# Two RMS norms whose per-token factor is applied behind the gemm instead of ahead of it

## The chip, the core and the metric

The kernel runs on one core of a Trainium2 chip. The metric is the device time of one execution in microseconds, as the median of several runs. TensorE (PE) does the matmuls, VectorE (DVE), ScalarE (ACT) and GpSimd (POOL) the rest, and SyncE (SP) issues the DMAs. Each engine works through its own queue in order; between engines there are only semaphores, which the program waits for.

## What is computed

Two transformer blocks on 512 tokens of width 1024, all in float32. The first block has a state-space branch, a stick-breaking attention branch, a gated merge and a feed-forward part; the second has a gated linear attention layer (GLA) and a forgetting attention layer (Fox), each followed by a gated per-layer embedding (PLE). The parts that matter here are the two norms that feed a gemm:

```python
def rmsnorm(x, g):
    y = x * lax.rsqrt(jnp.mean(x * x, axis=-1, keepdims=True) + EPS)
    return y * g
# norm 1, feed-forward part
hid = jax.nn.relu(rmsnorm(h, norm_mlp) @ w_ff1)
h = h + (hid * hid) @ w_ff2
# norm 4, Fox layer
proj = rms_norm(h, norm_mixer[1]) @ fox_w_in
q, k, v, g, f_logit = split(proj)
log_f = log_sigmoid(f_logit + b_f)
qh, kh = rms_norm(heads(q), q_gain), rms_norm(heads(k), k_gain)
o = fox_attention(qh, kh, heads(v), cumsum(log_f))
h = h + (o * silu(g)) @ fox_w_out
```

The factor `rsqrt(...)` is one number per token; the gain `g` is one number per channel.

## The kernel before

All activations lie with channels on the 128 partitions and the 512 tokens along the row; a tensor of width 1024 is eight chunks of 128x512. `h` is the residual stream. Each gemm operand is split in two parts, `hi` (rounded to the format of the fast matmul) and `lo` (the rest), and each product is three matmuls, hi*hi, lo*hi and hi*lo (`three`, lines 498 to 500). The weights stream in as 105 units of 128x2048; for each unit SyncE starts a DMA into `wraw`, ScalarE copies it to `whi` (`split_hi`, line 1044) and VectorE writes the difference to `wlo` (`split_lo`, line 1596), which counts `lo_done`; there are two slots.

A norm (number j) goes like this: ScalarE squares each chunk of `h` (`square`, line 1065), GpSimd adds six of the chunk squares and VectorE the last (line 374), TensorE sums over the partitions (`norm_sums`, line 562), VectorE computes the root in twelve small steps (line 1625 and lines 1604 to 1615), TensorE spreads the factor over the partitions into a PSUM bank (`norm_spread`, line 572), and then for each chunk VectorE writes `un` = h * gain * factor (line 1652), ScalarE `uhi`, VectorE `ulo` (line 1645). The gemm takes chunk k as soon as `u_ready` counts it.

Norm 1 stands between the `w_out` gemm (`residual`, line 1934, adds its result to `h`) and the feed-forward loop `ff`. Each pass of `ff` has two halves; a half takes two weight units of `w_ff1` (four 128x512 results), ScalarE's `relu`, VectorE's square, the split into `hdhi` and `hdlo`, and two units of `w_ff2` whose results VectorE adds to `h` (line 1960).

Norm 3 and the PLE gate gemm come after the GLA layer. Norm 4 stands between that gate (`ple_gate`, lines 2096 and 2098 add to `h`) and the Fox layer. `narrow_and_next` (line 528) then interleaves the 16-row gemm of the forget gate with half of the gemm for the first q and k; it begins with a wait for the weight split of both units. `fox_prepare` and `fox_log` turn the forget gate into a running sum: ScalarE takes Identity (with the bias), Abs, Exp and Ln, VectorE min, difference and scan. Each of the eight Fox pairs has two heads. `fox_evac` copies q and k out of PSUM, `fox_squares`, `fox_qk_sums` (line 915) and `fox_qk_norm` normalise them, `fox_qk_hi` and `fox_qk_lo` split them, `fox_v_evac` copies v and TensorE transposes it (line 921), `fox_g_evac` copies g. In the loop, pair i's attention and pair i+1's four gemms interleave on TensorE in this fixed order: scores 0 (lines 933 to 937), q gemm, transposes of the probabilities 0 (line 951), scores 1, k gemm, weighted values 0, transposes 1, `fox_qk_sums`, v gemm, weighted values 1, transposes of v, g gemm. VectorE finds row maxima (line 2164), normalises (line 2178) and splits the probabilities (`ptlo`, line 2186). Before the change the four copies of a pair (q, k, v, g) are ScalarE's, placed where their gemm has ended.

Of the kernel before, what the change touches and what calls it, by code (L numbers as in the profile page):

```python
# [25 lines left out]
P = 128  # L26
T = 512
# [94 lines left out]
def build(nc, wstream, xT, pT, vecs_d, cst_d, s5p_d, wa2_d, outT):  # L122
    ctx = ExitStack()
    with ctx:
# [96 lines left out]
        with scope() as s:  # L221
            rl = sb("rl", [P, 2, T], F32, s)
            hd = sb("hd", [P, 2, T], F32, s)
            hdhi = sb("hdhi", [P, 4, T], F32R, s)
            hdlo = sb("hdlo", [P, 4, T], F32R, s)
        with scope() as m:
            og = sb("og", [P, DC, T], F32, m)
# [58 lines left out]
        BOTH = 2  # L286
        N_CST = 10
# [30 lines left out]
        un_done, u_hi, u_ready = sem("norm_scaled"), sem("norm_hi"), sem("u_ready")  # L318
        gss_done, fln_done, fy_done = sem("gla_sums"), sem("fox_norm_log"), sem("fox_norm_guess")
# [3 lines left out]
        s5_exp, s5_arg, s5_trig, s5_inv = sem("s5_exp"), sem("s5_arg"), sem("s5_trig"), sem("s5_inverse")  # L323
# [97 lines left out]
        def _(pool):  # L421
# [8 lines left out]
            def s5_powers():  # L430
# [14 lines left out]
                pool.wait_ge(s5_inv, 1)  # L445
# [49 lines left out]
        def _(pe):  # L495
# [8 lines left out]
            def gemm(n, slot, blocks, cols, hi, lo, by_k=False, k_wait=None, part=None):  # L504
# [12 lines left out]
                if by_k:  # L517
                    for k in range(blocks[0][2]):
                        if k_wait is not None:
                            k_wait(k)  # L520
                        for b in blocks:
                            step(b, k)
                else:
# [4 lines left out]
            def narrow_and_next(n, j):  # L528
# [253 lines left out]
            def ff(i):  # L782
                for q in range(2):
# [214 lines left out]
            norm_sums(1)  # L998
            norm_spread(1)
            with nc.tensor.Fori(0, FFB // 2 - 1) as i:  # L1000
                ff(i)
# [37 lines left out]
        def _(act):  # L1039
# [1389 lines left out]
```

## Time and profile before

| | us |
|---|---|
| median of 3 runs | 1553.38 (1552.86 to 1556.38) |
| the profiled execution's own time | 1558.66 |
| its span, from the first to the last instruction | 1556.9 |
| TensorE busy in it | 1433.3 (92%) |
| VectorE busy | 949.2 (61%) |
| ScalarE busy | 712.2 (46%) |
| GpSimd busy | 81.8 (5%) |
| mean granted TensorE clock | 0.963 of full speed |

The profile is one execution taken by the hardware profiler. Times in it are microseconds from the start of the span. A row of the timeline gives start, duration, engine, line, operation, the names of output and inputs, and in brackets how long the engine had been idle before and whose result ended that. Matmuls overlap, so that a duration is longer than the distance between two starts. Full clock is 2.4 GHz (1.00 in the rows), the lower level is 1.2 GHz (0.50).

### The profile page before, as it was taken

The page shows a single profiled execution, that of the slowest core. Times are in us where ns is not written, and L with a number is a line of the kernel's source. Part 1 is how long each engine was busy: PE and PEld are TensorE (multiplying, and loading weights), DVE is VectorE, ACT ScalarE, POOL GpSimd, SP SyncE. Part 2 cuts the span into 40 slices and gives each one's busy share as a digit, 9 for nine tenths or more (in the row PEclk, how much of TensorE's full clock was granted, in tenths as well). Part 3 has the DMA queues.
Part 4 walks back from the last instruction along what each step waited for, and adds up shares of the span by engine and source line. Part 5 has one row for each costly group of instructions (what it writes and reads, how often), then busy time and mean ns, then how long its engine had stood idle before and what let it go on. Part 6 is the DMA issues. An engine that isn't in the chain of part 4 may idle for free.

```text
span 1556.9 us, 18015 instructions
## 1 busy us (share of the span) xinstructions
PE 1433.3 (92%) x6912; PEld 1193.2 (77%) x6912; DVE 949.2 (61%) x1324; ACT 712.2 (46%) x940; POOL 81.8 (5%) x81
## 2 busy tenths in 40 slices
PE   4798889999989999999979999999789999996996
PEld 3687777788868888888868898787667777775875
DVE  6798776444354444444479676536776667777365
ACT  4577767332232222222246443334375666556251
POOL 3000000000200000000020000031100000000202
PEclk9999999999989999999989999999799999996998
DMA  5111011322212322222321122223121111111211
GB/s 188 55 54 55 1 55 54 109 90 99 98 65 81 108 84 104 90 99 81 108 82 55 54 85 76 96 81 109 55 81 54 54 54 54 54 54 68 81 55 54
DMA packets 19237, 118.16 MB, mean 76 GB/s; under 512 B 2400, under 2 KB 3680, under 8 KB 5616
## 3 DMA queue, kind: packets, MB, share of 16 engines
q1 hardware_dynamic: 18896, 116.38, 20.9%
q0 software_dynamic: 288, 1.05, 0.2%
q8 instruction: 37, 0.61, 0.2%
q14 instruction: 16, 0.13, 0.0%
HBM read 115.32 MB, written 2.10 MB: 75 GB/s over the span
## 4 chain that ended last, share of the span: by engine, by line
PE 68%; DVE 16%; ACT 11%; issue 5%; DVEq 0%; DMA 0%; ACTq 0%
PE ps L498 21%; PE ps L499 20%; PE ps L500 20%; DVE wlo L1596 1%; PE ps L681 1%; ACT whi L1044 1%; PE ps L951 1%; ACT fq L1044 1%; ACT fka L1044 1%; PE ps L562 1%; DVE att L1841 1%; DVE nmax L2164 1%; DVE acc L374 1%; ACT pthi L1044 1%; ACT att L1163 1%
## 5 line engine op out<-in xcount | busy, mean ns | idle before, releaser
L498 PE MATMUL ps<-uhi,whi 128*128 128x512 f32 x1168 | 469.2, 402 | 12.7 <-DVE ulo L1645 5.9
L499 PE MATMUL ps<-ulo,whi 128*128 128x512 f32 x1168 | 460.0, 394 | 0.0
L500 PE MATMUL ps<-uhi,wlo 128*128 128x512 f32 x1168 | 459.6, 393 | 0.0
L1596 DVE TENSOR_TENSOR wlo<-wraw,whi 128x2048 fp32r<-128x2048 f32 x105 | 240.2, 2290 | 109.8 <-ACT whi L1044 108.3
L1044 ACT ACTIVATE whi<-wraw 128x2048 fp32r<-128x2048 f32 x105 | 200.3, 1908 | 189.2 <-PE ps L500 189.0
L498 PEld LDWEIGHTS ps<-uhi,whi 128*128 128x128 f32 x1168 | 222.7, 191 | 66.5 <-issue 16.3
L500 PEld LDWEIGHTS ps<-uhi,wlo 128*128 128x128 f32 x1168 | 222.4, 190 | 47.8
L499 PEld LDWEIGHTS ps<-ulo,whi 128*128 128x128 f32 x1168 | 223.0, 191 | 45.9 <-issue 1.9
L498 PE MATMUL ps<-hdhi,whi 128*128 128x512 f32 x256 | 101.3, 396 | 0.0
L499 PE MATMUL ps<-hdlo,whi 128*128 128x512 f32 x256 | 101.3, 396 | 0.0
L500 PE MATMUL ps<-hdhi,wlo 128*128 128x512 f32 x256 | 101.2, 396 | 0.0
L1960 DVE TENSOR_TENSOR h<-ps,h 128x512 f32<-128x512 f32 x64 | 44.1, 690 | 54.7 <-PE ps L500 54.5
L1952 DVE TENSOR_TENSOR hd<-rl 128x512 f32<-128x512 f32 x32 | 22.0, 690 | 86.3 <-ACT rl L1287 86.3
L1287 ACT ACTIVATE rl<-ps 128x512 f32<-128x512 f32 x32 | 19.2, 599 | 118.0 <-PE ps L500 117.3
L2186 DVE TENSOR_TENSOR ptlo<-ps,pthi 128x1280 fp32r<-128x1280 f32 x16 | 23.9, 1491 | 63.8 <-ACT pthi L1044 63.8
L500 PEld LDWEIGHTS ps<-hdhi,wlo 128*128 128x128 f32 x256 | 48.1, 188 | 11.7
L499 PEld LDWEIGHTS ps<-hdlo,whi 128*128 128x128 f32 x256 | 48.1, 188 | 11.6
L498 PEld LDWEIGHTS ps<-hdhi,whi 128*128 128x128 f32 x256 | 48.1, 188 | 11.6
L1934 DVE TENSOR_TENSOR h<-ps,h 128x512 f32<-128x512 f32 x24 | 16.6, 691 | 65.0 <-PE ps L500 65.0
L1044 ACT ACTIVATE uhi<-un 128x512 fp32r<-128x512 f32 x48 | 30.1, 632 | 52.9 <-DVE un L1652 52.5
L1065 ACT ACTIVATE sq<-h 128x512 f32<-128x512 f32 x56 | 33.2, 621 | 41.6 <-DVE h L1934 24.2
L1480 ACT ACTIVATE pr<-ps,nmax 128x512 f32<-128x512 f32 (+1 forms) x64 | 32.9, 527 | 39.6 <-DVE nmax L2164 39.6
(391 smaller groups left out, 2371.5 us busy)
## 6 DMA issues: line engine op xcount, KB each, us to landing
wraw<-wstream SPq DMA_DIRECT2D x105, 1024.0 KB, 4.7
h<-xT SPq DMA_DIRECT2D x4, 512.0 KB, 5.6
outT<-pp SPq DMA_DIRECT2D x8, 256.0 KB, 2.1
s5b<-s5p_d SPq DMA_DIRECT2D x1, 1024.0 KB, 11.8
pe_in<-pT POOLq DMA_DIRECT2D x2, 512.0 KB, 3.7
cst_in<-cst_d SPq DMA_DIRECT2D x5, 64.0 KB, 10.1
reset<-cst_d SPq DMA_DIRECT2D x1, 256.0 KB, 11.1
ones<-cst_d SPq DMA_DIRECT2D x1, 64.0 KB, 2.2
```

The costliest lines, as they stand in the source:

```text
L498: nc.tensor.matmul(out, lh, rh, start=start, stop=False, skip_group_check=True)
L499: nc.tensor.matmul(out, lh, rl_, start=False, stop=False, skip_group_check=True)
L500: mm = nc.tensor.matmul(out, ll, rh, start=False, stop=stop, skip_group_check=True)
L1044: return A(out, in_, ACT.Copy, scale=scale)
L1065: A(sq[:, c % 2, :], h[:, c, :], ACT.Square).then_inc(sq_done, 1)
L1287: A(rl[:, m % 2, :], ps[:, a + m, :], ACT.Relu).then_inc(rl_done, 1)
L1480: e = A(pr[:, at], zf[:, at], ACT.Exp, bias=nmax[:, col], accum_out=rsum[:, col])
L1596: V.tensor_tensor(wlo[:, slot, :], wraw[:, slot, :], whi[:, slot, :], ALU.subtract).then_inc(lo_done, 1)
L1934: V.tensor_tensor(h[:, m, :], ps[:, banks[b] + k, :], h[:, m, :], ALU.add).then_inc(h_added, 1)
L1952: V.tensor_tensor(hd[:, m % 2, :], rl[:, m % 2, :], rl[:, m % 2, :], ALU.mult).then_inc(hd_done, 1)
L1960: V.tensor_tensor(h[:, m, :], ps[:, bank, :], h[:, m, :], ALU.add).then_inc(h_added, 1)
L2186: V.tensor_tensor(ptlo[:, :], tf, pthi[:, :], ALU.subtract).then_inc(pt_ready, 1)
```

## The change

Norm 1 and norm 4 no longer write `un`. While the residual adds run, ScalarE writes `uhi` as h * gain (`gained_hi`) and VectorE the rest as `ulo` (`gained_lo`); the gemm works on these. The sums are issued on TensorE inside the gemm, after the sixth of eight k steps, and the spread behind it. ScalarE keeps the spread factor in SBUF (`keep_rms`). Behind the gemm VectorE multiplies with it: for norm 1 in one operation with the maximum of `relu`, and ScalarE squares; for norm 4 in the copies of the forget gate, q, k, v and g, which so move from ScalarE to VectorE. The PLE gate gemm ahead of norm 4 gets operand buffers of its own (`u3hi`, `u3lo`), since `uhi` and `ulo` are now written while it runs. The first pass of `ff` is taken out of its loop. `gemm` takes the blocks of the `ff1` units one after the other, except in the first unit. On TensorE the first v gemm moves ahead of `fox_qk_sums(0)`. The cut diff:

```diff
@@ TensorE
                     gemm_part(n + 1, k // 2, k % 2)
+                    if j == 4 and k == 5:
+                        norm_sums(j)
...
-            def ff(i):
+            def ff(i, first=False):
...
-                    first = u_wait(1)
-                    pe.wait_ge(h_added, at - 4)
-                    gemm(n, s, two(a), 256, uhi, ulo, True, first)
+                    if first and q == 0:
+                        pe.wait_ge(h_added, 6)
+                        gemm(n, s, two(a), 256, uhi, ulo, True, u_wait(1), k_then=lambda k: norm_sums(1) if k == 5 else None)
+                        norm_spread(1)
+                        pe.wait_ge(h_added, 8)
+                    else:
+                        pe.wait_ge(h_added, at - 4)
+                        gemm(n, s, two(a), 256, uhi, ulo)
...
-            norm_sums(4)
+            pe.wait_ge(sg_done, 7)
+            narrow_and_next(U_F, 4)
             norm_spread(4)
-            narrow_and_next(U_F, 4)
             for k in range(DC // 2, DC):
                 for b in range(2):
                     gemm_part(U_FOX, k, b)
+            pe.wait_ge(qk_copy, 1)
+            gemm(U_FOX + 1, (U_FOX + 1) % 2, one(0), 256, uhi, ulo)
             fox_qk_sums(0)
             pe.wait_ge(qk_copy, 2)
-            gemm(U_FOX + 1, (U_FOX + 1) % 2, two(0), 256, uhi, ulo)
+            gemm(U_FOX + 1, (U_FOX + 1) % 2, one(1), 256, uhi, ulo)
             fox_transpose_values(0)
@@ ScalarE
+            def gained_hi(j, gain, c):
+
+                act.wait_ge(h_added, H_BASE[j] + c + 1)
+                A(uhi[:, c, :], h[:, c, :], ACT.Identity, scale=vec(gain, c)).then_inc(u_hi, 1)
+
+            def keep_rms(j, k, dst):
+
+                act.wait_ge(bc_done, j + 1 + (j > BOTH))
+                copy(dst[:, :], ps[:, SS_BANK[j], :]).then_inc(rms_kept, 1)
...
+                    if gain is not None:
+                        gained_hi(j, gain, 2 * k)
+                        gained_hi(j, gain, 2 * k + 1)
                     square(j, 2 * k)
                     square(j, 2 * k + 1)
...
-                    relu(0)
-                    relu(1)
-                    split_hi(None, n % 2, turn + (n + 2) // 2, base + 2)
+                    square_hid(0)
+                    square_hid(1)
                     hid_hi(0)
                     hid_hi(1)
-                    relu(2)
-                    relu(3)
+                    split_hi(None, n % 2, turn + (n + 2) // 2, base + 2)
+                    square_hid(2)
+                    square_hid(3)
                     split_hi(None, (n + 1) % 2, turn + (n + 3) // 2, base + 4)
                     hid_hi(2)
                     hid_hi(3)
...
+                    if layer == 0:
+                        for k in range(2):
+                            gained_hi(4, "norm_mixer1", 2 * b + k)
                     if b < 3:
                         split_static(n + b + 2)
...
-                act.wait_ge(block_done, DONE[U_F + 1])
-                own.do(A(fl[:, 0, :], ps[0:16, 2, :], ACT.Identity, bias=vecs[0:16, VEC["fox_b_f"]:VEC["fox_b_f"] + 1]))
+                split_static(U_F + 2)
+                act.wait_ge(f_scaled, 1)
+                own.do(A(fl[:, 0, :], fl[:, 0, :], ACT.Identity, bias=vecs[0:16, VEC["fox_b_f"]:VEC["fox_b_f"] + 1]))
                 own.sync()
                 A(fl[:, 1, :], fl[:, 0, :], ACT.Abs).then_inc(f_evac, 1)
-                split_static(U_F + 2)
...
-            norm(4)
+            keep_rms(4, 1, rms_fox)
             fox_prepare()
-            fox_evac(0, 0)
-            fox_evac(0, 1)
+            fox_log()
             fox_squares(0)
-            fox_log()
@@ VectorE
+            def gained_lo(j, gain, c):
+
+                dve.wait_ge(u_hi, 8 * j + c + 1)
+                V.scalar_tensor_tensor(ulo[:, c, :], h[:, c, :], vec(gain, c), uhi[:, c, :], ALU.mult,
+                                       ALU.subtract).then_inc(u_ready, 1)
...
+                    def relu(m):
+                        dve.wait_ge(block_done, base + (m + 1))
                         if m >= 2:
-                            dve.wait_ge(hd_ready, hid + (m - 1))
-                        V.tensor_tensor(hd[:, m % 2, :], rl[:, m % 2, :], rl[:, m % 2, :], ALU.mult).then_inc(hd_done, 1)
+                            dve.wait_ge(hd_done, hid + (m - 1))
+                        V.scalar_tensor_tensor(rl[:, m % 2, :], ps[:, a + m, :], 0.0, rms_ff[:, :], ALU.max,
+                                               ALU.mult).then_inc(rl_done, 1)
...
+                split_static(U_F + 2)
+                dve.wait_ge(rms_kept, 2)
+                dve.wait_ge(block_done, DONE[U_F + 1])
+                V.tensor_tensor(fl[:, 0, :], ps[0:16, 2, :], rms_fox[0:16, :], ALU.mult).then_inc(f_scaled, 1)
                 dve.wait_ge(f_evac, 1)
                 step(V.tensor_scalar(fl[:, 2, :], fl[:, 0, :], 0.0, None, ALU.min))
-                split_static(U_F + 2)
                 dve.wait_ge(f_ln_done, 1)
...
+            def fox_evac(i, k):
+
+                dve.wait_ge(block_done, i * 4 + (DONE[U_FOX] + 1 + k))
+                V.tensor_tensor(qk[:, k, :], ps[:, k, :], rms_fox[:, :], ALU.mult).then_inc(qk_copy, 1)
+
+            def fox_v_evac(i):
+                dve.wait_ge(block_done, i * 4 + (DONE[U_FOX] + 3))
+                V.tensor_tensor(fvT[:, :], ps[:, 0, :], rms_fox[:, :], ALU.mult).then_inc(fvT_ready, 1)
...
                 row_max(0)
                 fox_bias(i, 1)
+                fox_g_evac(i)
                 normalise(0)
+                if not last:
+                    fox_evac(i + 1, 0)
                 probs_lo(0)
                 row_max(1)
                 normalise(1)
+                if not last:
+                    fox_evac(i + 1, 1)
...
                     fox_bias(i + 1, 0)
                     fox_qk_norm(i + 1)
+                    fox_v_evac(i + 1)
                     split_lo(i * 2 + (U_FOX + 4), U_FOX % 2)
                     fox_qk_lo(i + 1)
...
-            norm(4, "norm_mixer1", [U_PLE0 + 6])
+            norm_rms(4, [U_PLE0 + 6])
             fox_prepare()
+            fox_evac(0, 0)
+            fox_evac(0, 1)
             fox_qk_norm(0)
             fox_bias_lo()
             fox_bias(0, 0)
             fox_qk_lo(0)
             split_static(U_FOX + 2)
+            fox_v_evac(0)
             fox_values_lo(0)
             split_static(U_FOX + 3)
```

## Rows read from the trace of the kernel before

**Rows 1.** The page, part 1: engine, busy us, share of the span, instructions.
```profile
PE 1433.3 (92%) x6912; PEld 1193.2 (77%) x6912; DVE 949.2 (61%) x1324; ACT 712.2 (46%) x940; POOL 81.8 (5%) x81
```

**Rows 2.** The page, part 5: busy and mean ns of one, idle before.
```profile
L1960 DVE TENSOR_TENSOR h<-ps,h 128x512 f32<-128x512 f32 x64 | 44.1, 690 | 54.7 <-PE ps L500 54.5
```

**Rows 3.** Timeline of TensorE at norm 1: start, duration, line, operation.
```profile
431.44 0.40 PE L500 MATMUL ps<-mhi,wlo 128*128 128x512 f32 x1
434.01 1.86 PE L562 MATMUL ps<-ones,acc 128*128 128x1 f32 x8 [2.17 <-DVE acc L374]
438.30 2.07 PE L572 MATMUL ps<-ident,rstd 128*128 128x128 f32 x8 [2.43 <-DVE rstd L1606]
442.69 0.77 PE L498 MATMUL ps<-uhi,whi 128*128 128x512 f32 x1 [2.32 <-DVE ulo L1645]
...
455.21 0.39 PE L498 MATMUL ps<-uhi,whi 128*128 128x512 f32 x1
...
466.77 0.40 PE L498 MATMUL ps<-hdhi,whi 128*128 128x512 f32 x1
```

**Rows 4.** Single microseconds: busy PE, PEld, DVE, ACT, POOL; granted clock; DMA; GB/s.
```profile
443.00:444.00 1.00, 1.00 (x3) 0.81 (x3) 0.96 (x3) 0.63 (x1) 0.00 (x0) 0.50 1.00 426
...
1134.00:1135.00 1.00, 0.08 (x1) 0.08 (x1) 0.00 (x0) 0.98 (x2) 0.00 (x0) 1.00 0.48 197
...
1151.00:1152.00 1.00, 1.00 (x5) 0.99 (x5) 1.00 (x1) 0.10 (x1) 0.00 (x0) 0.50 0.00 0
```

**Rows 5.** Timeline of TensorE at norm 3, sums and spread inside a gemm.
```profile
1046.51 0.95 PE L562 MATMUL ps<-ones,acc 128*128 128x1 f32 x8
...
1051.59 1.05 PE L572 MATMUL ps<-ident,rstd 128*128 128x128 f32 x8
```

**Rows 6.** Timeline at norm 4: last residual add, weight split, start of the gemm.
```profile
1101.96 1.64 DVE L2098 TENSOR_TENSOR h<-h,sg 128x512 f32<-128x512 f32 x1
...
1104.17 1.89 ACT L1044 ACTIVATE whi<-wraw 128x2048 fp32r<-128x2048 f32 x1
...
1109.20 2.29 DVE L1596 TENSOR_TENSOR wlo<-wraw,whi 128x2048 fp32r<-128x2048 f32 x1
...
1113.68 0.77 PE L498 MATMUL ps<-uhi,whi 128*128 128x512 f32 x1 [2.27 <-issue]
```

**Rows 7.** Timeline of the Fox prologue: ScalarE, VectorE and TensorE.
```profile
1130.23 1.28 ACT L1428 ACT_TABLE_LOAD   x1
1131.53 0.63 ACT L1428 ACTIVATE fl<-fl 16x512 f32<-16x512 f32 x1
...
1134.92 1.98 PE L915 MATMUL ps<-qksq,headones 128*128 128x512 f32 x4 [1.77 <-ACT qksq L1445]
...
1137.65 1.21 DVE L2122 TENSOR_TENSOR_SCAN fl<-biases,fl 16x512 f32<-16x512 f32 x1
1139.37 1.23 DVE L2131 TENSOR_SCALAR f_half<-ps 128x1024 f32<-128x1024 f32 x1 [0.51 <-ACT f_t L1450]
...
1150.51 2.29 DVE L1596 TENSOR_TENSOR wlo<-wraw,whi 128x2048 fp32r<-128x2048 f32 x1
...
1150.75 1.12 PE L921 MATMUL ps<-ident,fvT 128*128 128x128 f32 x4 [2.92 <-ACT fvT L1044]
```

**Rows 8.** Timeline of one Fox pair's end and the next one's start.
```profile
1182.31 0.62 PE L921 MATMUL ps<-ident,fvT 128*128 128x128 f32 x4
1182.88 0.75 DVE L2135 SCALAR_TENSOR_TENSOR qk<-qk,vecs,f_y 128x512 f32<-128x512 f32 x1
1188.24 0.39 PE L933 MATMUL ps<-fka,fq 128*128 128x512 f32 x1
1189.29 1.92 ACT L1044 ACTIVATE whi<-wraw 128x2048 fp32r<-128x2048 f32 x1
1193.45 1.68 DVE L2164 TENSOR_REDUCE nmax<-ps 128x1 f32<-128x512 f32 x4
...
1196.79 0.66 PE L951 MATMUL ps<-ident,pr 128*128 128x128 f32 x4 [1.18 <-DVE pr L2178]
```

More of the change, by code:

```diff
@@ L502, in three, with gemm @@
                     mm.then_inc(done, 1)
-            def gemm(n, slot, blocks, cols, hi, lo, by_k=False, k_wait=None, part=None):
+            def gemm(n, slot, blocks, cols, hi, lo, by_k=False, k_wait=None, part=None, k_then=None):
                 pe.wait_ge(lo_done, n + 1)
@@ L522, in gemm @@
                             step(b, k)
+                        if k_then is not None:
+                            k_then(k)
                 else:
@@ L905, in ple_gate @@
                         pe.wait_ge(sg_done, 8 * layer + 2 * (b - 1))
-                    gemm(n + b, (n + b) % 2, two(2 * (b % 2)), 256, uhi, ulo, b == 0, u_wait(j) if b == 0 else None)
+                    gemm(n + b, (n + b) % 2, two(2 * (b % 2)), 256, hi, lo, b == 0, u_wait(j) if b == 0 else None)
             TB = 5
@@ L997, in _ @@
             merge()
[L998 to L1000 removed]
+            ff(0, True)
+            with nc.tensor.Fori(1, FFB // 2 - 1) as i:
                 ff(i)
@@ L1263, in merge, with split_squares @@
                 sums_hi(n + 12, 6)
-                split_squares(U_OUT, 1)
-            def split_squares(n, j, between=None):
+                split_squares(U_OUT, 1, gain="norm_mlp")
+            def split_squares(n, j, between=None, gain=None):
                 for k in range(4):
@@ L1436, in fox_bias_hi @@
                 copy(nchi[:, :], fl[:, 2, :]).then_inc(f_exp, 1)
-            def fox_evac(i, k):
-                act.wait_ge(block_done, i * 4 + (DONE[U_FOX] + 1 + k))
-                copy(qk[:, k, :], ps[:, k, :]).then_inc(qk_copy, 1)
             def fox_squares(i):
@@ L1495, in fox @@
                 exps(0)
-                if not last:
-                    fox_evac(i + 1, 0)
-                else:
+                if last:
                     act.wait_ge(g_copy, FOX_PAIRS)
@@ L1540, in _ @@
             merge()
-            norm(1)
-            with nc.scalar.Fori(0, FFB // 2 - 1) as i:
+            keep_rms(1, 0, rms_ff)
+            ff(0)
+            with nc.scalar.Fori(1, FFB // 2 - 1) as i:
                 ff(i)
@@ L1618, in rsqrt, with norm_rms @@
                 newton(y, half, tmp, out, done)
-            def norm_scale(j, between=()):
+            def norm_rms(j, between=()):
                 if j not in (0, BOTH):
                     norm_chunk_sum(dve, V, j, DC - 1)
+                for n in between:
+                    split_static(n)
                 dve.wait_ge(ss_done, j + 1)
@@ L1637, in norm_scale, with norm @@
                 return ps[:, SS_BANK[j], :]
-            def norm(j, gain, between=()):
+            def gained_lo(j, gain, c):
+                dve.wait_ge(u_hi, 8 * j + c + 1)
+                V.scalar_tensor_tensor(ulo[:, c, :], h[:, c, :], vec(gain, c), uhi[:, c, :], ALU.mult,
+                                       ALU.subtract).then_inc(u_ready, 1)
+            def norm(j, gain, between=(), uh=uhi, ul=ulo):
                 scale = norm_scale(j, between)
@@ L1925, in merge, with residual @@
                 up(n + 12, 6, 0)
-                residual(U_OUT, (4, 6, 0, 2))
-            def residual(n, banks, between=None):
+                residual(U_OUT, (4, 6, 0, 2), gain=(1, "norm_mlp"))
+            def residual(n, banks, between=None, gain=None):
                 for b in range(4):
@@ L1936, in residual @@
                         split_static(n + b + 2)
+                    if gain is not None:
+                        gained_lo(*gain, 2 * b)
+                        gained_lo(*gain, 2 * b + 1)
                     if b == 1 and between is not None:
@@ L1960, in add @@
                         V.tensor_tensor(h[:, m, :], ps[:, bank, :], h[:, m, :], ALU.add).then_inc(h_added, 1)
-                    square(0)
-                    square(1)
+                    relu(0)
+                    relu(1)
                     lo(0)
@@ L1966, in ff @@
                     split_lo(n + 2, s)
-                    square(2)
-                    square(3)
+                    relu(2)
+                    relu(3)
                     lo(2)
@@ L2234, in _ @@
             merge()
-            norm(1, "norm_mlp", [U_OUT + 5])
-            with nc.vector.Fori(0, FFB // 2 - 1) as i:
+            norm_rms(1, [U_OUT + 5])
+            dve.wait_ge(rms_kept, 1)
+            ff(0)
+            with nc.vector.Fori(1, FFB // 2 - 1) as i:
                 ff(i)
```

53 lines of the change are left out of this document (29 added, 24 removed).

## The prediction

> **What bounds the kernel now.** I read the page's first part, then TensorE's idle stretches (the waits by engine, then the timeline of each stretch), then the queues of VectorE and ScalarE beside them. TensorE is busy 92% of the span [rows 1], so time is lost or won where TensorE waits. At norm 1 (the MLP's) TensorE ends the `w_out` gemm at 431.84, sums the squares at 434.01, waits 2.43 for the root, spreads the factor at 438.30 and starts the first `ff1` gemm at 442.69, at half clock [rows 3, 4]. Norm 4 (Fox) has the same shape: the gemm starts at 1113.68 [rows 6]. Behind norm 4 TensorE waits twice more, 1.77 and 2.92 us [rows 7]. In the steady Fox pair it waits only 1.18 before the probability transposes, and gets V just in time [rows 8]. What counts is therefore who feeds TensorE in each of three stretches, not busy shares.
>
> **Norm 1: minus 11.3 us.** Removed are the wait for sums, root and spread ahead of the gemm, eight `un` and the slow clock behind them. Added per chunk: a scaled copy `gained_hi` on ScalarE and `gained_lo` on VectorE, beside the residual gemm; for chunks 0 to 5 they have gemm time to spare, so I cost them at nothing (without that cover each would cost about 0.7, the row of a 128x512 VectorE operation [rows 2]). TensorE goes on at 431.67. Full-clock matmuls start 0.227 apart (51 starts from 455.21 to 466.77 [rows 3]), so 36 of them bring k=5 to its end at 439.8. By then the last chunk is long squared and summed: its residual add ends at 432.6 (0.69 after the gemm's 431.84 [rows 2, 3]), behind it stand `gained_hi` and two squares on ScalarE, 0.63 each like the Exp of [rows 7], and two chunk sums, one on GpSimd, whose price I take as twice VectorE's 0.69 (bounds once and three times): 436.6. Inside a running stream of matmuls sums and spread take 0.95 and 1.05 [rows 5] instead of 1.86 and 2.07 [rows 3]. The root's 2.43 lies beside the twelve matmuls of k=6,7 (2.7). So two units of 96 matmuls end at 431.67 + 96 x 0.227 + 2.0 = 455.5 instead of 466.77. Bounds: 10.8 to 12.
>
> The feed-forward loop only swaps engines: `relu` (a PSUM read, 0.7 like the residual add) goes to VectorE and `square` to ScalarE. For the last pair of hidden chunks: relu 0.7, square 0.65, weight copy 1.9 (ahead of `hid_hi` in ScalarE's queue), `hid_hi` 0.65, `lo` 0.7 make 4.6 after the block's end [rows 2, 6, 7], while the third k step of `ff2` starts 24 x 0.227 = 5.4 after it. Price nothing, with 0.8 to spare.
>
> **Norm 4 and the Fox prologue: plus 11.5 us.** TensorE may not start the narrow gemm before `lo_done` counts the unit behind it too. That unit's ScalarE copy is queued behind the new `gained_hi` and two squares. In the trace the last residual add took 1.64 instead of 0.69 and ended at 1103.60 [rows 2, 6]; with the square now behind `gained_hi` it should end at 1102.9 (between 1102.65 and 1103.6). Then `gained_hi` and two squares 1.8 (three times about 0.6), copy 1.9, `wlo` 2.3 [rows 6]: the gemm starts at 1108.9, not 1113.68. So far a gain of 4.8, and it is given back:
> - 36 matmuls plus the slow clock's 2.3 (the norm 1 gemm of 48 took 13.2 instead of 10.9 [rows 3, 4]) lead to 1119.4, sums to 1120.2, the root to 1122.6, k=6,7 and the spread to 1123.7. TensorE then has 24 matmuls left and is done at 1129.2.
> - Now it waits for `qk_copy`, the scaled copy of q. This stands on VectorE behind all of `fox_prepare`, with its wait for the logarithm: kept factor 1124.4, `whi` 1.9 and `wlo` 2.3 of the next unit 1128.6, product 0.7, Identity and Abs 0.65 each, table load 1.28 and Exp 0.63, a second load and Ln 2.0, difference 0.7, scan 1.21 [rows 7]: 1136.5, and the copy 0.7: 1137.2. TensorE idles 8.0 us. Before, ScalarE copied q straight after Exp.
> - V's gemm now comes ahead of `fox_qk_sums`: 5.4 plus 2.3 for a slow clock: 1145.0; the sums 1.98 [rows 7]: 1146.9; Ln about 1.2 (estimated from the scan's row), and `f_half` at 1148.1 instead of 1139.37.
> - From `f_half` to the end of the `wlo` behind `fox_qk_lo` took 13.4 us (1139.37 to 1152.80 [rows 7]), and VectorE's order there is kept. So 1161.5; then only V's copy, moved here from ScalarE, 0.7. The transposes of V start at 1162.2 instead of 1150.75: plus 11.5. `fox_g_evac(0)` adds 0.7 before the first probabilities, but K's gemm, started at half clock, ends as late. The bounds are 8 (no slow clock in either place) and 14 (slow stretches half as long again).
>
> On two table loads the trace and a rule differ. In the row, the load takes 1.28 and Exp starts 0.02 after its end [rows 7]. The Trainium skill (ScalarE: Activation LUTs, What ACT_TABLE_LOAD costs) puts 2.66 us on a switch of table sets, its drain included; by that the forecast would be 1569.1 instead of 1566.3. I go by the row.
>
> **The Fox loop: plus 12.7 us.** Four copies of a pair move from ScalarE to VectorE. Three are covered: q's and k's stand where VectorE waited for `pthi`, and g's delays the first probabilities by 0.72, but ScalarE, rid of its own g copy, starts the second weight copy right at the gemm's end (1188.4, where the scores take over) instead of 1189.29 [rows 8], which brings row maxima forward by 0.85. Sum: the transposes at 1196.79 would come 0.13 earlier after the g gemm's end than now, minus 0.13 per pair; in the last pair minus 0.4. If that cover fails, g costs 0.7 a pair. The fourth, V's, isn't covered. TensorE asks for V's transposes at 1182.31; ScalarE had copied V as soon as its gemm ended. On VectorE the copy stands behind `fox_qk_norm`, whose last operation runs from 1182.88 to 1183.63 [rows 8]: copy until 1184.3, TensorE idles 2.0 us. Queued behind this are the g gemm, the second weight split and the next pair's row maxima, so nothing absorbs it: seven times 2.0 less 6 x 0.13 and 0.4 is 12.7. Bounds: 10.5 (stall 1.7) to 16 (g's cover fails too).
>
> **Sum.** -11.3 + 11.5 + 12.7 = +12.9. The profiled run took 1558.66 (its span 1556.9 and 1.8 around it) and would take 1571.6; on the median of the runs shown, 1553.38, which is 5.3 lower, it is 1566.3. The likeliest case's own range, from the bounds of the three terms, is 1560 to 1573. About 0.2% (3.1 us) is what a measurement of this kernel can tell from no change.
>
> **Rivals.**
> - *The clock falls in each pair.* After a gap of 1.77 the granted clock stayed at 1.00, after 2.92 it was at 0.50 [rows 4, 7]; the new gap of 2.0 lies between, nearer to the first. A slow stretch cost 2.3 at norm 1: seven make 16, and 1582; a few of them, 1571 to 1576. Chance 0.17.
> - *The feed-forward hand-over is late.* It decides when the chain of 4.6 grows past 5.4; 1 us late in each of 8 half passes is 8 us, 1574. Chance 0.05.
> - *The sums don't run beside the gemm*, because GpSimd's chunk sums end after k=5: TensorE waits there, some 3 us of norm 1's gain go, 1569. Against it: 439.8 stands against 436.6. Chance 0.05.
> - *V is copied in time in the loop*, the prologue as above: -11.3 + 11.5 - 1 = -0.8, 1552.6, no change. It decides when the copy ends before 1182.31. Chance 0.08.
> - *Faster: VectorE's queue runs ahead.* ScalarE, with four copies of about 0.6 less per pair, hands over sooner, so that q's copy follows its gemm and V's is done when asked for. It decides when `fox_qk_norm` ends 2.0 earlier, before 1181.6. Then norm 1 keeps its 11.3, norm 4 brings the 4.8 of its earlier gemm less the sums and spread inside it and the slow clock, about 1, and the loop 1: 1540.1. For it: VectorE is busy 61% [rows 1], so it has room. Against it: the operations ahead of `fox_qk_norm` wait for TensorE's own transposes, which no ScalarE copy holds up. Chance 0.10.
>
> **How the numbers follow.** Forecast 0.55, rivals as given. Slower: 0.55 + 0.17 + 0.05 + 0.05 = 0.82; same 0.08; faster 0.10. The range goes from 1551 (V in time) to 1578 (most clock falls); left out are the faster case and the full seven falls.
>
> **What would show it.** Right: TensorE runs on without a gap at 431.8; the narrow gemm starts near 1108.9 less norm 1's 11.3; TensorE waits some 8 us for VectorE's q copy and some 10 for V's first copy; each Fox pair takes 1.9 longer, with a 2 us wait of the V transposes for `fvT`. Wrong: q's copy placed ahead of the logarithm in time, pairs as long as before, `ff2` waiting for `hdlo`, or a gap inside the first `ff1` gemm.

## The result and the profile after

| | before | after |
|---|---|---|
| median of 4 runs, us | 1554.88 (1552.86 to 1557.33) | 1571.16 (1570.60 to 1574.64) |
| ratio, 95% interval | | 1.0106 (1.0087 to 1.0125) |
| the profiled execution, us | 1558.66 | 1574.64 |
| its span, us | 1556.9 | 1572.9 |
| mean granted TensorE clock | 0.963 | 0.965 |

The change makes the kernel 16.3 us slower by the medians; the two profiled spans differ by 16.0. Both profiled executions took some 3.6 us more than the median of their kernel, so what one trace shows of the clock holds for that execution. Rows of a changed kernel carry the line numbers of its own file (`three` stands in lines 504 to 506 there). The first part of the page answers [rows 1]:

```profile
PE 1432.2 (91%) x6912; PEld 1190.7 (76%) x6912; DVE 967.5 (62%) x1341; ACT 696.8 (44%) x910; POOL 79.3 (5%) x81
```

TensorE does the same work in the same busy time. VectorE has 18.3 us more, ScalarE 15.4 less. Neither is near its limit, so busy shares do not explain 16 us. What does is the distance between the two traces, place by place (start of the named row, after less before):

| place on TensorE | before | after | shift |
|---|---|---|---|
| first `ff2` matmul behind norm 1 | 466.77 | 455.20 | -11.57 |
| end of the PLE gate gemm, ahead of norm 4 | 1100.56 | 1090.90 | -9.66 |
| first transposes of V | 1150.75 | 1151.93 | +1.18 |
| transposes of the first probabilities, pair 1 | 1160.50 | 1161.79 | +1.29 |
| the same, pair 8 | 1414.54 | 1433.04 | +18.50 |
| end of the span | 1556.9 | 1572.9 | +16.0 |

**Norm 1** pays as forecast. The timeline of TensorE (start, duration, line, operation), which answers [rows 3]:

```profile
431.54 0.39 PE L504 MATMUL ps<-uhi,whi 128*128 128x512 f32 x1
...
439.73 0.95 PE L572 MATMUL ps<-ones,acc 128*128 128x1 f32 x8
440.54 0.48 PE L504 MATMUL ps<-uhi,whi 128*128 128x512 f32 x1
...
443.39 1.05 PE L582 MATMUL ps<-ident,rstd 128*128 128x128 f32 x8
444.20 0.48 PE L504 MATMUL ps<-uhi,whi 128*128 128x512 f32 x1
...
455.20 0.40 PE L504 MATMUL ps<-hdhi,whi 128*128 128x512 f32 x1
```

No row has a bracket: the `ff1` gemm follows `w_out` without a wait, the sums and the spread stand inside it, and no matmul runs at half clock.

**The Fox prologue** answers [rows 6, 7]. TensorE, then ScalarE and VectorE in the order of time:

```profile
1090.50 0.40 PE L506 MATMUL ps<-u3hi,wlo 128*128 128x512 f32 x1
1099.00 0.77 PE L504 MATMUL ps<-uhi,whi 128*128 128x512 f32 x1 [8.11 <-issue]
...
1127.61 0.80 PE L504 MATMUL ps<-uhi,whi 128*128 128x512 f32 x1 [7.93 <-DVE qk L2169]
...
1151.93 0.47 PE L937 MATMUL ps<-ident,fvT 128*128 128x128 f32 x1 [9.78 <-DVE fvT L2173]
```

```profile
1096.61 2.29 DVE L1611 TENSOR_TENSOR wlo<-wraw,whi 128x2048 fp32r<-128x2048 f32 x1 [0.17 <-ACT whi L1061]
...
1118.89 0.67 DVE L2154 TENSOR_TENSOR fl<-ps,rms_fox 16x512 f32<-16x512 f32 x1
1120.99 1.28 ACT L1464 ACT_TABLE_LOAD   x1
1122.29 0.63 ACT L1464 ACTIVATE fl<-fl 16x512 f32<-16x512 f32 x1
1122.93 1.28 ACT L1468 ACT_TABLE_LOAD   x1
...
1125.76 1.21 DVE L2159 TENSOR_TENSOR_SCAN fl<-biases,fl 16x512 f32<-16x512 f32 x1
1126.90 1.25 DVE L2169 TENSOR_TENSOR qk<-ps,rms_fox 128x512 f32<-128x512 f32 x2
...
1148.98 2.29 DVE L1611 TENSOR_TENSOR wlo<-wraw,whi 128x2048 fp32r<-128x2048 f32 x1
1151.19 0.68 DVE L2173 TENSOR_TENSOR fvT<-ps,rms_fox 128x512 f32<-128x512 f32 x1
```

The gemm behind norm 4 starts 8.1 after the gate gemm instead of 13.1, right behind the weight split `wlo` that it waits for (1096.61 + 2.29). Then TensorE waits 7.93 for the copy of q, which stands in VectorE's queue behind the whole chain of the forget gate (product, ScalarE's Exp and Ln with a table load each, scan), and 9.78 for the copy of V, which stands behind the next weight split. Both operands had been in PSUM for at least as long.

**The Fox loop** answers [rows 8]; one of the pairs:

```profile
1263.47 0.75 DVE L2185 SCALAR_TENSOR_TENSOR qk<-qk,vecs,f_y 128x512 f32<-128x512 f32 x1
1264.13 0.68 DVE L2173 TENSOR_TENSOR fvT<-ps,rms_fox 128x512 f32<-128x512 f32 x1
1264.87 0.33 PE L937 MATMUL ps<-ident,fvT 128*128 128x128 f32 x1 [1.81 <-DVE fvT L2173]
1271.06 1.92 ACT L1061 ACTIVATE whi<-wraw 128x2048 fp32r<-128x2048 f32 x1 [1.69 <-PE ps L506]
...
1279.15 0.33 PE L967 MATMUL ps<-ident,pr 128*128 128x128 f32 x1 [0.93 <-DVE pr L2228]
```

V's copy follows the q and k norm at once, and still TensorE has waited 1.81 for it. Pairs with no more than that take 38.08 (1241.07 to 1279.15) instead of 36.27. Three of seven take 39.64, because the clock falls behind this wait. Single microseconds of those three, and of a pair in which it did not fall (the columns are those of [rows 4]):

```profile
1186.00:1187.00 1.00, 1.00 (x5) 0.90 (x4) 1.00 (x1) 0.98 (x2) 0.00 (x0) 0.50 0.00 0
1227.00:1228.00 1.00, 1.00 (x4) 0.75 (x3) 0.97 (x2) 1.00 (x2) 0.00 (x0) 0.50 0.00 0
1381.00:1382.00 1.00, 1.00 (x4) 0.73 (x3) 0.94 (x3) 1.00 (x2) 0.00 (x0) 0.50 0.00 0
1266.00:1267.00 1.00, 1.00 (x6) 0.78 (x6) 1.00 (x1) 0.98 (x2) 0.00 (x0) 1.00 0.00 0
```

### The profile page after: what moved, and what is told of

It is laid out like the page before. It is cut to its first block, busy times and chain, and to the rows that moved or that the text cites. A ratio compares the mean times of both kernels' runs of the same rounds, so it can differ in the third digit from the quotient of the medians.

```text
span 1572.9 us, 17943 instructions
## 1 busy us (share of the span) xinstructions
PE 1432.2 (91%) x6912; PEld 1190.7 (76%) x6912; DVE 967.5 (62%) x1341; ACT 696.8 (44%) x910; POOL 79.3 (5%) x81
## 3 DMA queue, kind: packets, MB, share of 16 engines
q1 hardware_dynamic: 18896, 116.38, 20.7%
q0 software_dynamic: 288, 1.05, 0.2%
## 4 chain that ended last, share of the span: by engine, by line
PE 69%; DVE 16%; ACT 9%; issue 5%; DVEq 0%; DMA 0%; ACTq 0%
PE ps L504 21%; PE ps L506 21%; PE ps L505 21%; DVE wlo L1611 1%; PE ps L691 1%; ACT whi L1061 1%; PE ps L967 1%; DVE nmax L2214 1%; DVE att L1868 1%; ACT pthi L1061 1%; ACT att L1190 1%; DVE atlo L1872 1%; PE ps L572 1%; DVE acc L381 1%; ACT att L1188 1%
## 5 line engine op out<-in xcount | busy, mean ns | idle before, releaser
L504 PE MATMUL ps<-uhi,whi 128*128 128x512 f32 x1104 | 445.8, 404 | 23.1 <-issue 8.7
L505 PE MATMUL ps<-ulo,whi 128*128 128x512 f32 x1104 | 436.3, 395 | 0.0
L506 PE MATMUL ps<-uhi,wlo 128*128 128x512 f32 x1104 | 436.1, 395 | 0.0
L504 PEld LDWEIGHTS ps<-uhi,whi 128*128 128x128 f32 x1104 | 211.5, 192 | 72.6 <-issue 18.2
L506 PEld LDWEIGHTS ps<-uhi,wlo 128*128 128x128 f32 x1104 | 211.1, 191 | 45.9
L505 PEld LDWEIGHTS ps<-ulo,whi 128*128 128x128 f32 x1104 | 211.7, 192 | 44.1 <-issue 1.9
L1319 ACT ACTIVATE hd<-rl 128x512 f32<-128x512 f32 x32 | 20.2, 632 | 117.1 <-DVE rl L1982 117.1
L1982 DVE SCALAR_TENSOR_TENSOR rl<-ps,rms_ff 128x512 f32<-128x512 f32 x32 | 22.0, 690 | 72.4 <-PE ps L506 70.4
L2236 DVE TENSOR_TENSOR ptlo<-ps,pthi 128x1280 fp32r<-128x1280 f32 x16 | 23.9, 1492 | 46.6 <-ACT pthi L1061 46.6
L381 POOL TENSOR_TENSOR acc<-acc,sq 128x512 f32<-128x512 f32 x25 | 44.4, 1777 | 94.8 <-ACT sq L1082 93.2
```

Source lines behind the costliest of these rows:

```text
L381: eng.tensor_tensor(acc[:, :], sq[:, 0, :] if c == 1 else acc[:, :], sq[:, c % 2, :], ALU.add).then_inc(acc_done, 1)
L504: nc.tensor.matmul(out, lh, rh, start=start, stop=False, skip_group_check=True)
L505: nc.tensor.matmul(out, lh, rl_, start=False, stop=False, skip_group_check=True)
L506: mm = nc.tensor.matmul(out, ll, rh, start=False, stop=stop, skip_group_check=True)
L1319: A(hd[:, m % 2, :], rl[:, m % 2, :], ACT.Square).then_inc(hd_done, 1)
L1982: V.scalar_tensor_tensor(rl[:, m % 2, :], ps[:, a + m, :], 0.0, rms_ff[:, :], ALU.max, ALU.mult).then_inc(rl_done, 1)
```

## The experiments

The theory: norm 1's half is a pure gain; the loss sits in the Fox stage, in the places that the copies of q, V and g have in VectorE's queue. Rivals: the halves act on each other; VectorE simply has too much work for a pair; TensorE's new order (V's gemm ahead of the sums) is to blame; or the clock, not the waits.

| run | median, us | ratio to before (95%) |
|---|---|---|
| n1_only | 1545.63 | 0.9941 (0.9922 to 0.9961) |
| n4_only | 1584.80 | 1.0192 (1.0176 to 1.0207) |
| pro_q | 1561.22 | 1.0044 (1.0030 to 1.0058) |
| pro_v | 1568.50 | 1.0087 (1.0066 to 1.0109) |
| loop_v | 1567.38 | 1.0076 (1.0056 to 1.0097) |
| loop_vg | 1559.11 | 1.0025 (1.0015 to 1.0034) |
| loop_late | 1600.40 | 1.0290 (1.0273 to 1.0307) |
| fox_all | 1548.30 | 0.9941 (0.9918 to 0.9964) |
| fox_best | 1536.78 | 0.9873 (0.9856 to 0.9889) |
| n1_swap | 1531.83 | 0.9846 (0.9825 to 0.9867) |
| fox_last | 1530.96 | 0.9847 (0.9831 to 0.9863) |

Kernels that are the same up to there start the narrow gemm behind norm 4 between 1094.40 (pro_q) and 1099.00 (the changed kernel). So single profiles are compared by stretches that begin there, not by their ends.

### The two halves alone: n1_only, n4_only

```diff
-            keep_rms(4, 1, rms_fox)
+            norm(4)
...
-            norm_rms(4, [U_PLE0 + 6])
+            norm(4, "norm_mixer1", [U_PLE0 + 6])
```

n1_only takes back everything that belongs to norm 4 (gained copies, the gate gemm's own operand buffers, TensorE's order, the copies of q, k, v and g) and keeps norm 1; n4_only is the reverse.

> Norm 1 with the feed-forward loop alone has the change; norm 3, norm 4 and the Fox stage are as before. Theory (the whole loss sits in VectorE's queue in the Fox stage, norm 1 is a gain by itself): 1554.9 - 11.6 = 1543.3 (1541.5 to 1545). Rival (the moved relu and square, or later stages, give the 11.6 back when norm 4 is untouched): 1550 to 1556.

> The changed kernel with norm 1 and the feed-forward loop as before: norm 4 and the Fox stage alone. If the two halves are independent: 1571.2 + 11.6 = 1582.8, or by the runs of n1_only 1571.2 + 9.1 = 1580.3 (1579 to 1585). If norm 1's half had caused part of the loss further down: 1577 or less.

Measured: n1_only 9.1 under the kernel before (its interval allows 6.1 to 12.1; its profile has the first `ff2` matmul at 455.39, as the changed kernel has it at 455.20), n4_only 29.9 over it. n1_only lies 0.6 above the range expected for it, n4_only inside its own. The sum of the two, 20.8, stands against 16.3 for both together, each with an interval of 2.4 to 3.1 to either side. So the runs show no sign that norm 1's half loses anything further down; the loss is the Fox half's.

### The first copy of q: pro_q

```diff
                 V.tensor_tensor(fl[:, 0, :], ps[0:16, 2, :], rms_fox[0:16, :], ALU.mult).then_inc(f_scaled, 1)
+                fox_evac(0, 0)
+                fox_evac(0, 1)
...
             fox_prepare()
-            fox_evac(0, 0)
-            fox_evac(0, 1)
```

> The changed kernel, with the first copies of q and k on VectorE straight behind the product for the forget gate instead of behind the logarithm, difference and scan. Queue theory: q is copied at 1120.4 instead of 1127.6, the V gemm runs without a stop and at full clock to 1126.1, the squares follow Ln (1126.1), f_half starts at 1128.3 instead of 1137.85: 9.5 less, 1561.7. Rival (TensorE's new order, V's gemm ahead of the sums, with the slow clock, is what costs): 2 less, 1569.

Measured: 9.9 less. The timeline of TensorE in pro_q:

```profile
1094.40 0.77 PE L504 MATMUL ps<-uhi,whi 128*128 128x512 f32 x1 [8.11 <-issue]
...
1114.94 0.50 PE L504 MATMUL ps<-uhi,whi 128*128 128x512 f32 x1 [0.53 <-DVE qk L2171]
...
1120.69 0.70 PE L931 MATMUL ps<-qksq,headones 128*128 128x512 f32 x1
...
1137.95 0.48 PE L937 MATMUL ps<-ident,fvT 128*128 128x128 f32 x1 [9.81 <-DVE fvT L2175]
```

The wait for q falls from 7.93 to 0.53, the V gemm takes 5.7 instead of 7.3 and runs at full clock, and from the start of the narrow gemm to V's transposes it is 43.55 instead of 52.93. TensorE's new order is untouched, so the rival that puts the loss on it is out. The 9.81 behind it is left.

### The first copy of V: pro_v

```diff
+            fox_v_evac(0)
             fox_qk_norm(0)
...
             split_static(U_FOX + 2)
-            fox_v_evac(0)
             fox_values_lo(0)
```

> The changed kernel, with the first copy of V on VectorE ahead of the q and k norm instead of behind the weight split. The copy is then done before the g gemm ends. If the wait of 9.8 that the profile shows for it is worth its length: 1571.2 - 9.8 = 1561.4. Queue theory: the next in line holds: the scores wait for the split q and k until 1147.3, and the q gemm of the next pair for its weights until 1151.3 instead of starting at 1155.5; row maxima 3.6 earlier: 1567.6.

Measured: 2.7 less, not 9.8. TensorE in pro_v, and two single microseconds of its clock:

```profile
1140.39 0.27 PE L937 MATMUL ps<-ident,fvT 128*128 128x128 f32 x1
...
1149.74 0.80 PE L504 MATMUL ps<-uhi,whi 128*128 128x512 f32 x1 [0.45 <-DVE wlo L1611]
```

```profile
1145.00:1146.00 1.00, 0.17 (x1) 0.18 (x2) 0.73 (x2) 1.00 (x2) 0.00 (x0) 0.50 0.00 0
1150.00:1151.00 1.00, 1.00 (x3) 0.81 (x4) 1.00 (x2) 0.00 (x0) 0.00 (x0) 0.50 0.27 57
```

The transposes follow the g gemm without a wait, but behind them TensorE waits 4.84 for the split q and k and then for `wlo`. A wait of 9.78 was worth 2.7, for the next in line was late by most of the rest. And the clock, down in this wait, stays down over the next q gemm (7.4 instead of 5.7).

### V's copy in the loop: loop_v, loop_vg

loop_v gives `newton` a callback ahead of its last step, and the loop hands it V's copy; loop_vg also moves g's copy:

```diff
-                    fox_qk_norm(i + 1)
-                    fox_v_evac(i + 1)
+                    fox_qk_norm(i + 1, lambda: fox_v_evac(i + 1))
...
-                fox_g_evac(i)
                 normalise(0)
+                fox_g_evac(i)
```

> The changed kernel, with V's copy in the loop pulled up inside the q and k norm, ahead of the last step of its root (VectorE's work is the same, only its order differs). Queue theory: the seven stalls of 1.8 go, 12.6; if the falls of the clock in three pairs hang on these stalls, another 4.9: 1571.2 - 17.5 = 1553.7; if the falls have another cause, 1558.6. Rival (VectorE has too much work in a pair, four copies of 0.7 more): what stands behind the copy is late instead, and no more than 3 is won: 1568 or more.

Measured: 3.8 less, near the rival's number. The V stall did go, but something behind it was late instead, and three falls of the clock stayed. In loop_v, by time:

```profile
1257.81 0.69 DVE L2175 TENSOR_TENSOR fvT<-ps,rms_fox 128x512 f32<-128x512 f32 x1
1259.09 0.29 PE L937 MATMUL ps<-ident,fvT 128*128 128x128 f32 x1
1266.26 1.92 ACT L1061 ACTIVATE whi<-wraw 128x2048 fp32r<-128x2048 f32 x1
1273.02 0.69 DVE L2179 TENSOR_TENSOR gr<-ps,rms_fox 128x512 f32 x1
1274.36 0.43 PE L967 MATMUL ps<-ident,pr 128*128 128x128 f32 x1 [1.97 <-DVE pr L2230]
```

V's transposes have no bracket. But the wait for the probabilities grew from 0.93 to 1.97. The g gemm ends at 1265.18, and ScalarE starts the second weight copy 1.08 later, after its q, k and V splits; in the changed kernel the V stall had held the g gemm back so far that this copy began right at its end (1271.06 against 1271.02). With g's copy of 0.7 ahead of the normalising, the probabilities come 9.2 after the g gemm instead of 8.4 in the kernel before. So the V stall had hidden the price of the g copy.

> As loop_v (V's copy pulled up inside the q and k norm), and g's copy behind the first head's normalising instead of ahead of it. loop_v won only 3.8, since the probabilities, behind the copies of V and g on VectorE, came 1.97 late instead of 0.92. Theory now (the places of the V and g copies are the loop's whole loss, and the clock falls at stalls of 1.8 to 2): the V stall stays away, the wait for the probabilities falls to 1.36, a pair takes 36.5 and no pair has a clock fall: 1571.2 - 7 x 1.6 - 4.9 = 1555.1. Rival (VectorE has too much work for a pair): a third wait opens, 1562 or more.

Measured: 12.1 less than the changed kernel, 4 short of the forecast. The loop itself did what was expected:

```profile
1196.01 0.33 PE L967 MATMUL ps<-ident,pr 128*128 128x128 f32 x1 [1.36 <-DVE pr L2230]
...
1232.47 0.33 PE L967 MATMUL ps<-ident,pr 128*128 128x128 f32 x1 [1.37 <-DVE pr L2230]
```

A pair takes 36.46, the wait is 1.36, and the clock is 1.00 in all seven pairs. From the start of the narrow gemm to the last pair's first transposes it is 317.8 instead of 334.0: 16.3 less, for 16.1 expected. With VectorE's work unchanged, order alone did this, and "too much work" falls. Behind that row 2.7 is given back; fox_last shows where most of it arises.

### A longer stall: loop_late

```diff
-                    fox_v_evac(i + 1)
                     split_lo(i * 2 + (U_FOX + 4), U_FOX % 2)
+                    fox_v_evac(i + 1)
```

> The changed kernel, with V's copy in the loop one place later still, behind the weight split of 2.2. The wait for V grows from 1.8 to 4.05 in seven pairs. If a stall on this path costs its length: 7 x 2.25 = 15.7 more, 1586.9; if the clock now falls in every pair instead of three of seven, 4 x 1.6 more, 1593.3. Rival (the stall's length is absorbed behind, only the clock costs): 1571.2 + 6.4 = 1577.6.

Measured: 29.2 more than the changed kernel, above both. One pair:

```profile
1227.30 0.48 PE L937 MATMUL ps<-ident,fvT 128*128 128x128 f32 x1 [4.01 <-DVE fvT L2173]
...
1243.07 0.33 PE L967 MATMUL ps<-ident,pr 128*128 128x128 f32 x1 [0.93 <-DVE pr L2228]
```

The stall is 4.0 and costs its length, and the clock falls in all seven pairs. Where it is low for some 3.5 us a pair takes 41.7 (1201.34 to 1243.07), that is 38.08 + 2.2 + 1.4; where for some 7 us, as in three of the seven, up to 43.0. The forecast missed the longer lows. In this trace the seven pairs take 24.3 more than in the changed kernel's; the 29.2 is by the medians.

### All moves together: fox_all, fox_best, n1_swap, fox_last

> The changed kernel with loop_vg's two moves, pro_q's and pro_v's together. Queue theory: 1571.2 - 16.1 (loop_vg) - 9.9 (pro_q, measured 1561.2) - 3.6 (with q early, V's copy lets the first row maxima start at 1140.3 instead of 1143.9 in pro_q's time) = 1541.6. Rival (the four share one cost, or the norm 4 part loses by itself): 1550 or more.

Measured 1548.3, 6.7 over the forecast. Of that 4 are loop_vg's own miss. Of the 3.6 for V only 1.7 came: from the end of the gate gemm to the first probabilities it is 59.9, in pro_q 61.5, because the next q gemm again runs at half clock, 8.3 instead of 5.7. So with the copies well placed the Fox prologue is as long as before the change (59.9), though its gemm starts 5.0 sooner. TensorE's rows show what takes this back: the slow q gemm 2.6, the 72 matmuls up to q and k, now with the sums and the spread among them, 1.2 (20.7 instead of 19.5), and the waits 0.8 (0.53, 4.86 and 0.45 instead of 1.77, 2.92 and 0.40).

fox_best adds two moves. The second, row maxima ahead of the weight split, would do in the kernel before as well:

```diff
                         A(sg[:, m % 2, :], ps[:, 2 * (b % 2) + k, :], ACT.Sigmoid).then_inc(sg_done, 1)
                     if layer == 0:
+                        if b == 3:
+                            split_static(n + 5)
                         for k in range(2):
                             gained_hi(4, "norm_mixer1", 2 * b + k)
...
                 row_max(0)
+                split_lo(i * 2 + (U_FOX + 3), (U_FOX + 1) % 2)
                 fox_bias(i, 1)
...
-                    split_lo(i * 2 + (U_FOX + 5), (U_FOX + 1) % 2)
```

> fox_all and two more moves: VectorE takes the first head's row maxima ahead of the second weight split of the pair, and the split of the unit that the narrow gemm waits for goes ahead of the last two gained copies on ScalarE and VectorE. The row maxima then follow the scores at once, so that the wait of 1.36 for the probabilities goes: 7 x 1.4 = 9.5 less; the narrow gemm starts some 2.8 earlier: 1541.6 - 9.5 - 2.8 = 1529.3. If the weight split, now later, holds up the exponentials or the V gemm instead: 1538 or more.

Measured: 1536.8, 7.5 over the forecast, most of which is fox_all's own miss: from fox_all to here it is 11.5 less, 12.3 expected. The narrow gemm starts 4.86 after the gate gemm instead of 8.1, and a pair takes 35.2 with a wait for probabilities of 0.05.

> n1_only with one more move, the one that fox_best has too: VectorE takes the first head's row maxima ahead of the second weight split of the pair. Norm 4 and the copies of q, k, v and g are as in the kernel before. The move takes away the wait of 1.17 for the probabilities in each pair: 1545.6 - 7 x 1.17 = 1537.4. If norm 4's half of the change, even with its copies well placed, is worth nothing, this comes as near to fox_best (1536.8) as 1534 to 1540; if norm 4's half is worth the 5.0 by which its gemm starts earlier, 1541.5 or more.

Measured: 1531.8, less than forecast and below fox_best, without norm 4's half. By the traces the row maxima's move took 8.1 off n1_only's seven pairs, as forecast, and 3.1 off what stands behind them; the medians differ by 13.8, of which no trace shows the rest. Its pairs have the same 35.2; its last stretch, from the last pair's first transposes to the end, takes 138.0, that of fox_best 143.2. Most of the difference arises here (TensorE's first weighted values of the last pair, in n1_swap, fox_best and then fox_last):

```profile
1400.07 0.50 PE L504 MATMUL ps<-pthi,fvhi 128*128 128x512 f32 x1 [0.27 <-DVE ptlo L2230]
```

```profile
1400.97 0.80 PE L504 MATMUL ps<-pthi,fvhi 128*128 128x512 f32 x1 [3.87 <-DVE ptlo L2245]
```

```profile
1399.38 0.49 PE L504 MATMUL ps<-pthi,fvhi 128*128 128x512 f32 x1 [0.97 <-DVE ptlo L2245]
```

In the last pair ScalarE's eight Silu stand ahead of the copy of the probabilities and wait for g. In fox_best ScalarE idles 2.7 for that copy of g, which loop_vg had moved behind the normalising. fox_last puts it back for the last pair alone:

```diff
                 row_max(0)
+                if last:
+                    fox_g_evac(i)
...
                 normalise(0)
-                fox_g_evac(i)
+                if not last:
+                    fox_g_evac(i)
```

> fox_best, with g's copy in the last pair straight behind the row maxima instead of behind the normalising. There ScalarE's eight Silu wait for g, and in loop_vg and fox_best they start only when g is copied, so that TensorE waits 3.5 and 3.9 for the weighted values instead of 1.7. If this is where the last pair gave time back: that wait falls from 3.87 to about 1.7 or less, 1536.8 - 2.5 = 1534.3. If the two Fox stages are then equal, norm 4's half is worth as much as n1_swap's old form: within 3 of 1531.8. Rival (the longer last stretch has another cause): 1536 to 1538, the wait as long.

Measured: 1530.96, level with n1_swap (0.9847 and 0.9846). The wait falls from 3.87 to 0.97, as forecast; the time falls by 5.8, or by 4.0 if each is taken by its ratio to the kernel before, more than the 2.5 forecast. So the late copy of g cost 2.9. Behind it the clock is at 0.50 for 6.4 us instead of 20.9, which goes with the rest; whether the shorter wait brought that, one trace of each does not show. Both kernels beat the kernel before by 1.5%. In both of them norm 1's half is in, and the copies of the pair and the row maxima are well placed; norm 4's half, at its best, is worth nothing that these runs can tell. The row maxima's move is no part of the change, and no run has it without norm 1's half.

## Why the prediction was right in sign and 3 us short

Forecast was +12.9 by the profiled run; measured is +16.0 by the spans (+16.3 by the medians). The 1566.3 lies 4.9 under the measured 1571.2, because it was set on a median of 1553.38, which a fourth run brought to 1554.88.

- **Norm 1: -11.3 forecast, -11.57 measured.** Every step held: no gap at the start, k=5 ends at 439.7 (439.8 forecast), sums 0.95 and spread 1.05, the last chunk sum done at 435.9 (436.6 forecast), GpSimd's part of it 1.34 (twice VectorE's row, 1.38). n1_only has the same start. That the size fits to 0.3 is in part luck: from the end of the `w_out` gemm to the first `ff2` matmul every kernel with norm 1's half takes 23.5, but the old form takes 34.9 in the kernel before and 33.6 in n4_only, with a shorter stretch at half clock, so that it is worth 10.1 to 11.4.
- **Feed-forward loop: nothing, and nothing it was.** The shift is still -11.57 at the norm behind the loop. The rival of a late hand-over did not come up.
- **No step had the 1.9 lost between there and norm 4.** The PLE gate gemm is 0.95 of it. The change gave it operand buffers of its own, for which the prediction had no term; with these its 192 matmuls take 45.4 instead of 44.5 at a granted clock of 1.00 (last section). The other 0.96 lies between norms 2 and 3, where the change touches nothing, and goes with the clock, which is at 0.50 there for 22.0 us instead of 19.8. In the traces of all runs this stretch takes from 240.4 (13.7 us at 0.50) to 244.5 (23.9 us).
- **Norm 4 and the prologue: +11.5 forecast, +10.84 measured.** The narrow gemm started 8.10 after the gate gemm (8.3 forecast), TensorE waited 7.93 for q (8.0) and 9.78 for V (10 forecast), and the V gemm, at half clock first, took 7.3 (7.7). The rows of the two table loads decided for the trace: Exp starts 0.02 after the load of 1.28, no drain is seen. The Trainium skill (ScalarE: Activation LUTs, What ACT_TABLE_LOAD costs) puts 2.66 on each switch; by that, an estimate, the wait for q would have been 2.8 longer, and it was not. pro_q and pro_v show both causes, and that the 9.78 was worth only 2.7 by itself.
- **Fox loop: +12.7 forecast, +17.3 measured: the term that was mis-sized.** The stall is 1.81 in each of seven pairs (2.0 forecast), 12.7 in all; but in three pairs the clock fell, which costs 1.6 each, 4.7. This is the rival *the clock falls in each pair*, come true in part. The nearest rows, a wait of 1.77 without a fall and one of 2.92 with one [rows 4, 7], did not say that equal waits could go both ways. loop_vg, with 1.36, had no fall, loop_late, with 4.0, seven. The count of three is that of the profiled execution.
- **The step on g's copy was right for a reason that hung on the stall.** The wait for the probabilities fell as forecast, from 1.18 to 0.93 (0.13 forecast), as long as V was late; loop_v shows that without the V stall the copies of V and g cost 0.8 a pair. So my rival *V is copied in time*, priced at -1 for the loop, was priced wrong: it would have been +5.6, and +9.4 with the three falls that loop_v has.
- **Behind the last pair's first transposes 2.5 came back**, of which I had 0.4. The wait for the weighted values there is 0.5 of it, 1.73 instead of 2.25; the rest goes with the clock, which is at 0.50 for 15.4 us behind that row instead of 22.8.
- **The rival *VectorE's queue runs ahead*** failed as argued: the wait for V was there in all seven pairs.

The terms add up: -11.57 + 1.91 + 10.84 + 17.32 - 2.50 = 16.0.

## What to carry to other kernels

Moving a per-token factor behind the gemm paid at norm 1, where it took sums, root and spread off the path and the engine that then applies it stood at that point anyway (relu); at norm 4, even with the copies well placed, it was worth nothing measurable. Where such a move shifts evacuations of PSUM to another engine, each one inherits that engine's queue, and its place in the queue has to be chosen by when its operand is ready. Price a wait by what is late next, not by its length: the 9.8 here was worth 2.7, and the seven waits of 1.8, which with the clock's falls added 17, gave back only 3.8 when they alone were taken away, since the copy of g was late next; with that moved too it was 12.1. When a stall goes, look again at what it had hidden.

## What the hardware showed that I had not expected

**Equal waits, unequal clock.** Counting the waits of the seven loop pairs that repeat, and the falls of the granted clock from 1.00 to 0.50 behind them: 1.17 (the kernel before, n1_only) and 1.36 (loop_vg, fox_all) none of seven; 1.8 three of seven in the changed kernel and in pro_v, two in pro_q and in n4_only; 1.97 (loop_v) three; 4.0 (loop_late) seven. What decides between the equal ones stays open. The Trainium skill (TensorE: Matmul & The Clock Gate, Part 1) says that the chip judges activity by a window that runs on regardless of the kernel; falls at some of several equal waits agree with that, but no run here shows the window.

**Two spacings of matmuls at one granted clock, by the operand's buffer.** The PLE gate gemm, in the kernel before (operands `uhi`, `ulo`) and in the changed one (`u3hi`, `u3lo`):

```profile
1088.16 0.39 PE L498 MATMUL ps<-uhi,whi 128*128 128x512 f32 x1
...
1099.72 0.39 PE L498 MATMUL ps<-uhi,whi 128*128 128x512 f32 x1
```

```profile
1080.23 0.40 PE L504 MATMUL ps<-u3hi,whi 128*128 128x512 f32 x1
...
1090.03 0.40 PE L504 MATMUL ps<-u3hi,whi 128*128 128x512 f32 x1
```

51 steps in 11.56 are 0.2267 apart, 42 steps in 9.80 are 0.2333, 3% more, both at 1.00. The feed-forward loops of both kernels have the same two spacings, in turns, `ff2` on `hdhi` and `hdlo` and `ff1` on `uhi` and `ulo`. In the changed kernel:

```profile
499.38 0.40 PE L504 MATMUL ps<-hdhi,whi 128*128 128x512 f32 x1
...
521.79 0.39 PE L504 MATMUL ps<-uhi,whi 128*128 128x512 f32 x1
...
543.57 0.40 PE L504 MATMUL ps<-hdhi,whi 128*128 128x512 f32 x1
```

96 steps take 22.41 on the one and 21.78 on the other. The gate gemm takes 44.50 to 44.52 in the three kernels that keep `uhi` and `ulo` for it (the kernel before, n1_only, n1_swap), and 45.42 to 45.44 in the ten that use `u3hi` and `u3lo`. So this is no scatter: the buffers cost the change 0.95. What of a buffer decides, its place in SBUF for one, no run separates.

**VectorE beside GpSimd.** Two `gained_lo` take 1.62 at norm 1. At the PLE gate, beside two chunk sums on GpSimd, they take 3.49, and GpSimd's two take 4.58 where one alone takes 1.34:

```profile
432.35 1.62 DVE L1663 SCALAR_TENSOR_TENSOR ulo<-h,vecs,uhi 128x512 fp32r<-128x512 f32 x2
433.78 1.34 POOL L381 TENSOR_TENSOR acc<-acc,sq 128x512 f32<-128x512 f32 x1 [6.10 <-ACT sq L1082]
...
1084.94 4.58 POOL L381 TENSOR_TENSOR acc<-acc,sq 128x512 f32<-128x512 f32 x2 [6.62 <-ACT sq L1082]
1086.58 3.49 DVE L1663 SCALAR_TENSOR_TENSOR ulo<-h,vecs,uhi 128x512 fp32r<-128x512 f32 x2
```

The gate gemm beside them does not explain it: at norm 1 the `ff1` gemm runs beside the 1.62 and the 1.34. In the kernel before, GpSimd's two sums take 4.31 at the gate, beside VectorE's weight split, which keeps its usual 2.29. That the two engines hold each other up is read from these overlaps; no run separated them.
